# Strassen block products for a quarter of the contraction in fourteen pairs of column chunks

**Profiler page.** One profiled execution on the slowest core, in us unless ns is written; L12 is line 12 of the kernel. 1 busy time (PEld: TensorE's weight loads), 2 busy tenths in 40 slices (PEclk: granted clock), 3 DMA queues, 4 the chain that ended last, 5 costly groups with the idle time before them and its releaser, 6 DMA issues.

```text
span 1046.8 us, 13654 instructions
## 1 busy us (share of the span) xinstructions
PE 1037.1 (99%) x4718; PEld 862.3 (82%) x4718; DVE 630.2 (60%) x791; ACT 485.9 (46%) x563; POOL 180.9 (17%) x271
## 2 busy tenths in 40 slices
PE   9999999999999999999999999999999999999997
PEld 7899888888788888888888888888888888888886
DVE  7455455555576445665666575656656567666455
ACT  7544444444453444454444543344446545444443
POOL 0101111111103200222232231223220010111003
PEclk9999999999999999999999999999999999999999
DMA  9868766666666666777777777788877557777653
GB/s 341 268 176 260 213 191 192 192 199 198 187 188 190 194 197 193 220 228 220 219 222 227 216 214 219 205 246 234 269 213 229 200 192 231 231 268 262 212 191 141
DMA packets 113706, 227.35 MB, mean 217 GB/s; under 512 B 9928, under 2 KB 16096, under 8 KB 113280
## 3 DMA queue, kind: packets, MB, share of 16 engines
q1 hardware_dynamic: 103680, 202.54, 63.1%
q0 software_dynamic: 9840, 23.75, 7.9%
q10 hardware_dynamic: 144, 0.52, 0.1%
HBM read 213.66 MB, written 13.12 MB: 217 GB/s over the span
## 4 chain that ended last, share of the span: by engine, by line
PE 96%; DVE 1%; DMA 1%; ACT 1%; issue 0%; SPq 0%; DVEq 0%; ACTq 0%
PE psum L1174 31%; PE psum L1175 31%; PE psum L1176 31%; DMA early<-started 1%; PE psum L1203 0%; PE psum L1207 0%; PE psum L1199 0%; PE psum L1295 0%; PE psum L1250 0%; DVE wl L766 0%; PE psum L1324 0%; PE psum L1249 0%; PE psum L1286 0%; PE psum L1285 0%; PE psum L1294 0%
## 5 line engine op out<-in xcount | busy, mean ns | idle before, releaser
L766 DVE TENSOR_TENSOR wl<-raw,wh 128x1024 fp32r<-128x1024 f32 (+1 forms) x368 | 445.6, 1212 | 382.1 <-ACT wh L521 380.6
L521 ACT CAST wh<-raw 128x1024 fp32r<-128x1024 f32 (+1 forms) x368 | 381.9, 1038 | 528.8 <-PE psum L1176 520.2
L1174 PE MATMUL psum<-wh,hh 128*128 128x512 f32 (+1 forms) x1276 | 495.7, 388 | 0.2 <-DVE keep L775 0.2
L1176 PE MATMUL psum<-wh,hl 128*128 128x512 f32 (+1 forms) x1276 | 491.1, 385 | 0.0
L1175 PE MATMUL psum<-wl,hh 128*128 128x512 f32 (+1 forms) x1276 | 491.0, 385 | 0.0
L1174 PEld LDWEIGHTS psum<-wh,hh 128*128 128x128 f32 x1276 | 239.5, 188 | 51.2 <-issue 3.5
L1176 PEld LDWEIGHTS psum<-wh,hl 128*128 128x128 f32 x1276 | 239.5, 188 | 46.3
L1175 PEld LDWEIGHTS psum<-wl,hh 128*128 128x128 f32 x1276 | 239.5, 188 | 45.8
L1174 PE MATMUL psum<-wh,yh 128*128 128x512 f32 x192 | 74.7, 389 | 0.0
L1175 PE MATMUL psum<-wl,yh 128*128 128x512 f32 x192 | 74.7, 389 | 0.0
L1176 PE MATMUL psum<-wh,yl 128*128 128x512 f32 x192 | 74.7, 389 | 0.0
(11 more groups left out here) (169 smaller groups left out, 492.0 us busy)
## 6 DMA issues: line engine op xcount, KB each, us to landing
raw<-w_in SPq DMA_DIRECT2D x264, 512.0 KB, 3.8
raw<-w_o SPq DMA_DIRECT2D x32, 512.0 KB, 3.8
raw<-w_in SPq DMA_DIRECT2D x24, 368.0 KB, 3.3
raw<-p_c SPq DMA_DIRECT2D x16, 512.0 KB, 3.7
raw<-p_a SPq DMA_DIRECT2D x16, 512.0 KB, 4.1
raw<-p_b SPq DMA_DIRECT2D x16, 512.0 KB, 4.5
early<-started SPq DMA_DIRECT2D x6, 768.0 KB, 10.1
keep<-x SPq DMA_DIRECT2D x8, 256.0 KB, 5.7
```

What stands on the lines that cost most here:

```text
L521: act.copy(wh[:, slot, 0:width], raw[:, slot, 0:width]).then_inc(high_split, 1)
L766: dve.tensor_tensor(wl[:, slot, 0:width], raw[:, slot, 0:width], wh[:, slot, 0:width].bitcast(F32), ALU.subtract).then_inc(low_split, 1)
L1174: pe.matmul(into, h, w_h[:, j], start=start, stop=False)
L1176: mm = pe.matmul(into, l, w_h[:, j], start=False, stop=stop)
```

**Old kernel.**

- time, median of 3 runs: 1049.28 us (1049.22 to 1049.36)
- the profiled execution's span: 1046.8 us
- TensorE matmul busy: 1037.1 us, 99% of the span, 4718 instructions
- VectorE busy: 630.2 us, 60%
- ScalarE busy: 485.9 us, 46%
- GpSimd busy: 180.9 us, 17%
- HBM: 217 GB/s over the span

**Reference program.**

```python
def reference(x, norm_g, w_in, a_ws, a_b, b_conv, p_a, p_b, p_c, w_o, rel_bias, final_g):
    h = rmsnorm(x, norm_g[0])
    proj = jnp.einsum('bsd,de->bse', h, w_in[0])          # 256 x 2048 @ 2048 x 18512
    (a_u, a_v, a_z, b_bg, b_cg, b_x, b_z, c_q, c_k, c_v, c_z,
     i_q, i_k, i_w, g_a, g_b, g_c) = split_columns(proj)
    y_a = spatial_gating(a_u, a_v, a_ws[0], a_b[0]) * jax.nn.silu(a_z)
    y_b = short_gated_conv(b_bg, b_cg, b_x, b_conv[0]) * jax.nn.silu(b_z)
    y_c = dsa_attention(c_q, c_k, c_v, i_q, i_k, i_w, rel_bias, topk) * jax.nn.silu(c_z)
    m = (jax.nn.sigmoid(g_a) * (y_a @ p_a[0]) + jax.nn.sigmoid(g_b) * (y_b @ p_b[0])
         + jax.nn.sigmoid(g_c) * (y_c @ p_c[0]))
    return rmsnorm(x + m @ w_o[0], final_g)
```

**Patch.** Of the chunks of `w_in`, 28 form 14 pairs of 1024 columns. In each pair the first 512 rows of the contraction are taken as a 2 x 2 block matrix (row blocks of 256, column chunks of 512), and the two token tiles as the other one; seven block products (P, U, W, Q, Z, V, R) in Strassen's scheme take the place of eight. Token sums are made once (`mixed`); sums of weight blocks are made in place in `raw` for every pair, and the products are combined on VectorE as they leave PSUM. The other 1536 rows of each chunk are multiplied as before (the plain operands). A pair has 19 operands through the ring: 7 of 6 matmuls and 12 of 12 matmuls. The scaling of the rows by the norm moves from the evacuation to the tokens, which are split a second time before the first pair, and the side steps are placed by the table `AFTER`. Loads go through six slots in place of four.

The diff, cut to its core (the steps between the operands keep their content and are left out; the first `split_pair` is ScalarE's, the second VectorE's):

```diff
--- before.py
+++ after.py
...
-PHASE1 = [(C_Z, 2)]
-PHASE2 = [(C_Q, 6), (B_G, 2)]
-PHASE3 = [(B_C, 2)]
-PHASE4 = [(B_X, 4)]
-PHASE5 = [(A_Z, 2), (A_U, 4), (G_B + 2 * N, 2)]
-PHASE6 = [(G_C, 4), (G_A, 4)]
-PHASE7 = [(G_B, 2)]
...
+PAIRS = 14
+PAIR_COLS = (C_Q, C_Q + 2 * N, C_Q + 4 * N, B_G, B_C, B_X, B_X + 2 * N, A_Z, A_U, A_U + 2 * N,
+             G_B + 2 * N, G_C + 2 * N, G_A, G_A + 2 * N)
+PLAIN_COLS = (G_C, G_C + N, G_B, G_B + N)
...
+OPS = 19
+LOADS = 16
+DEEP = 6
+OP_P, OP_U, OP_W, OP_Q, OP_Z, OP_V, OP_R = 0, 1, 2, 3, 4, 5, 8
+PLAIN = (6, 7, 9, 10, 11, 12, 13, 14, 15, 16, 17, 18)
+LAST_X, FIRST_Y, LAST_Y = 12, 13, 18
...
+AFTER = (1, 3, 5, 6, 7, 8, 9, 10, 11, 12, 13, 14, 15, 16, 17, 18)
...
+        sum_a, sum_d, sum_c, sum_e, sum_b = (psum[:, i] for i in range(5))
+        side = [psum[:, 5 + i] for i in range(3)]
...
+            sp.wait_ge(sq_done, 2 * T)
+            for p in range(PAIRS):
+                for i in range(LOADS):
+                    x, k0 = load_place(i)
+                    at = LOADS * p + i
+                    if at >= 2:
+                        sp.wait_ge(low_split, raw_free(at))
+                    slot, _ = load_turn(at)
+                    sp.dma_start(raw_of(at).rearrange("p (k c) -> p k c", k=KS),
+                                 w_in_v[:, k0:k0 + KS, PAIR_COLS[p] + x * N:PAIR_COLS[p] + (x + 1) * N]).then_inc(raw_loaded[slot], 16)
...
+            def split_pair(p, o):
+
+                n = FIRST + OPS * p + o
+                act.wait_ge(sub_used, n - RING + 1)
+                first = LOADS * p
+                if o in (OP_U, OP_W, OP_Z, OP_V):
+                    act.wait_ge(sums_ready, 4 * p + 1 + (OP_U, OP_W, OP_Z, OP_V).index(o))
+                    src = raw_of(first + (1 if o == OP_V else 0))
+                else:
+                    at = first + load_of(o)
+                    act.wait_ge(*loaded(at))
+                    src = raw_of(at)
+                act.copy(wh[:, n % RING], src).then_inc(high_split, 1)
+
...
+                    if o == LAST_X:
+                        act.wait_ge(tile0_done, CH2 + 2 * p + 1)
+                        act.wait_ge(part_ready, 3 * p + 2)
+                        act.copy(pair_out(p, 0, 0), sum_a).then_inc(evac[0], 1)
+                    split_next(p, o)
+                    if o == OP_P:
+                        if PAIR_COLS[p] == A_Z:
+                            act.wait_ge(gate_step, 1)
+                        act.copy(pair_out(p, 0, 0), sum_a).then_inc(kept_a, 1)
...
+            def split_pair(p, o):
+                n = FIRST + OPS * p + o
+                first = LOADS * p
+                dve.wait_ge(high_split, n + 1)
+                src = raw_of(first + (0 if o in (OP_U, OP_W, OP_Z) else 1 if o == OP_V else load_of(o)))
+                dve.tensor_tensor(wl[:, n % RING], src, wh[:, n % RING].bitcast(F32), ALU.subtract).then_inc(low_split, 1)
+                b11, b12, b22, b21 = (raw_of(first + i) for i in range(4))
+                if o == OP_P:
+                    dve.wait_ge(*loaded(first + 1))
+                    dve.wait_ge(low_split, n + 1)
+                    dve.tensor_tensor(b11, b12, b11, ALU.subtract).then_inc(sums_ready, 1)
+                elif o == OP_U:
+                    dve.wait_ge(*loaded(first + 2))
+                    dve.wait_ge(low_split, n + 1)
+                    dve.tensor_tensor(b11, b22, b11, ALU.subtract).then_inc(sums_ready, 1)
+                elif o == OP_W:
+                    dve.wait_ge(*loaded(first + 3))
+                    dve.wait_ge(low_split, n + 1)
+                    dve.tensor_tensor(b11, b21, b11, ALU.subtract).then_inc(sums_ready, 1)
+                elif o == OP_Q:
+                    dve.wait_ge(sums_ready, 4 * p + 3)
+                    dve.tensor_tensor(b12, b22, b12, ALU.subtract).then_inc(sums_ready, 1)
...
+            def mix_tokens(i):
+                a11, a12, a21, a22 = (scaled_of(k, KS)[:, :, t * P:(t + 1) * P] for t in range(T) for k in (0, KS))
+                if i == 0:
+                    dve.wait_ge(scaled_ready, 2 * KS)
+                    dve.tensor_tensor(mixed[:, 0], a21, a22, ALU.add).then_inc(mixed_ready, 1)
+                    dve.wait_ge(mixed_ready, 1)
+                    dve.tensor_tensor(mixed[:, 1], mixed[:, 0], a11, ALU.subtract).then_inc(mixed_ready, 1)
+                else:
+                    dve.tensor_tensor(mixed[:, 2], a11, a21, ALU.subtract).then_inc(mixed_ready, 1)
+                    dve.wait_ge(mixed_ready, 2)
+                    dve.tensor_tensor(mixed[:, 3], a12, mixed[:, 1], ALU.subtract).then_inc(mixed_ready, 1)
...
+            for p in range(PAIRS):
+                for o in range(OPS):
+                    for x, g in visits_at(o):
+                        visit(2 * p + x, g)
+                    done = FIRST + OPS * p + o + 1
+                    u2, u3, v22 = pair_out(p, 1, 0), pair_out(p, 0, 1), pair_out(p, 1, 1)
+                    if o == OP_W:
+                        dve.wait_ge(kept_a, p + 1)
+                        dve.wait_ge(sub_used, done)
+                        dve.tensor_tensor(u2, sum_b, pair_out(p, 0, 0), ALU.add).then_inc(part_ready, 1)
+                    elif o == OP_V:
+                        if PAIR_COLS[p] == G_C + 2 * N:
+                            dve.wait_ge(qk_spilled, 64 * HEADS)
+                            dve.wait_ge(logit_done, HEADS)
+                        dve.wait_ge(sub_used, done)
+                        dve.tensor_tensor(u3, sum_b, pair_out(p, 0, 0), ALU.add).then_inc(part_ready, 1)
+                        dve.wait_ge(part_ready, 3 * p + 2)
+                        dve.tensor_tensor(v22, sum_c, u3, ALU.add).then_inc(part_ready, 1)
+                    elif o == LAST_X:
+                        dve.wait_ge(sub_used, done)
+                        dve.wait_ge(part_ready, 3 * p + 3)
+                        dve.tensor_tensor(u3, sum_d, u3, ALU.add).then_inc(evac[1], 1)
+                    elif o == LAST_Y:
+                        dve.wait_ge(tile0_done, CH2 + 2 * p + 2)
+                        dve.tensor_tensor(u2, sum_c, u2, ALU.add).then_inc(evac[0], 1)
+                        dve.wait_ge(sub_used, done)
+                        dve.tensor_tensor(v22, sum_e, v22, ALU.add).then_inc(evac[1], 1)
+                    split_next(p, o)
...
+            def terms(dst, slot, k, high, low, start=False, stop=False):
+                w_h, w_l = (w[:, slot].rearrange("p (k c) -> p k c", k=KS) for w in (wh, wl))
+                for j in range(KS):
+                    pe.matmul(dst, high[j], w_h[:, j], start=start and j == 0, stop=False, skip_group_check=True)
+                    pe.matmul(dst, high[j], w_l[:, j], start=False, stop=False, skip_group_check=True)
+                    mm = pe.matmul(dst, low[j], w_h[:, j], start=False, stop=stop and j == KS - 1, skip_group_check=True)
+                return mm
+            def tokens(k0, t):
+                return [[w[:, k0 + j, t * P:(t + 1) * P] for j in range(KS)] for w in (hh, hl)]
+            def mixed_tokens(i):
+                return [[w[:, i, j] for j in range(KS)] for w in (mixed_h, mixed_l)]
+            def pair_operand(p, o):
+                n = FIRST + OPS * p + o
+                slot = n % RING
+                pe.wait_ge(low_split, n + 1)
+                if o in PLAIN:
+                    i = PLAIN.index(o)
+                    x, k0 = i // 6, 2 * KS + i % 6 * KS
+                    if p == 0 and x == 0:
+                        pe.wait_ge(again_low, 5 + k0 // KS)
+                    if o == FIRST_Y:
+                        pe.wait_ge(evac[1], CH2 + 2 * p)
+                    end = o in (LAST_X, LAST_Y)
+                    mm = terms((sum_a, sum_c)[x], slot, k0, *tokens(k0, 0), stop=end)
+                    if end:
+                        mm.then_inc(tile0_done, 1)
+                    mm = terms((sum_d, sum_e)[x], slot, k0, *tokens(k0, 1), start=o == FIRST_Y, stop=end)
+                elif o == OP_P:
+                    if p == 0:
+                        pe.wait_ge(again_low, 4 + KS)
+                    pe.wait_ge(evac[0], CH2 + max(2 * p - 1, 0))
+                    mm = terms(sum_a, slot, 0, *tokens(0, 0), start=True, stop=True)
+                elif o == OP_U:
+                    pe.wait_ge(evac[0], CH2 + 2 * p)
+                    mm = terms(sum_c, slot, 0, *mixed_tokens(0), start=True, stop=True)
+                elif o == OP_W:
+                    if p >= 1:
+                        pe.wait_ge(part_ready, 3 * p)
+                    mm = terms(sum_b, slot, 0, *mixed_tokens(1), start=True, stop=True)
+                elif o == OP_Q:
+                    pe.wait_ge(kept_a, p + 1)
+                    mm = terms(sum_a, slot, KS, *tokens(KS, 0))
+                elif o == OP_Z:
+                    pe.wait_ge(evac[1], CH2 + max(2 * p - 1, 0))
+                    mm = terms(sum_d, slot, KS, *tokens(KS, 1), start=True)
+                elif o == OP_V:
```

(274 more changed lines are left out.)

308 lines of the change are left out of this document (145 added, 163 removed).

**Predicted.** TensorE was taken to bound the changed stage, waiting on VectorE's serial chain at joints: 45 us of waits minus 19 us saved gives 26 us slower than 1049.3 us, 1075 us, range 1042 to 1096 us; chance of slower 0.73.

**After the run.** Run time went up by 4.1%.

The kernel takes 1091.86 us (median, 1090.73 to 1093.64) against 1049.32 us before: a ratio of 1.0407, 95% interval 1.0392 to 1.0422, or 42.5 us slower.

The account below looks back on a forecast made before the run.

Parts of the forecast that it names:

- 84 matmuls fewer, 19 us: In the fourteen pairs: 186 matmuls instead of 192 per pair, 0.226 us each, saving 19 us if TensorE never waits.
- VectorE's load fits, some 36 of 42 us: Per pair, VectorE gains splits, weight sums and evacuations, about 10.7 us, and in total still fits: some 36 of 42 us.
- A chain of 17.5 us from the last plain operands to the sixth product, TensorE has 15.0 us for it, so 2.5 us plus about 1 us for side steps per joint, 45 us in all: At thirteen joints: ten VectorE operations, three casts, three PSUM additions outlast three plain operands and five products; TensorE waits 3.5 us each.
- the 1 us for side steps: At each joint: attention, indexer and convolution steps standing in VectorE's order within the chain add about 1 us of TensorE waiting.
- The forecast of 26 us: Whole kernel: 45 us of waits at thirteen joints less 19 us of saved matmuls, so 26 us slower.

**Why the prediction was right.**

The forecast was 1075 us, slower, through waits at the joints between pairs; the kernel took 1091.9 us against 1049.3 us. The main cause of the measured outcome: at every joint, where one pair ends and the next begins, the seven block products are short on TensorE, while their operands come out of one serial chain on VectorE (split, weight sum, ScalarE's cast, next split). TensorE waited 39 us there, in thirteen joints. With the weight sums cut to 8 of their 1024 columns, so that most of each sum is left out, and nothing else changed the kernel took 1037.4 us, 54 us less than the change and 12 us less than before. With the same VectorE work added back away from the joints it still took 1037.1 us, so it is the place of the work and not its amount.

- "84 matmuls fewer, 19 us": the trace has 84 fewer starts, 0.227 us apart as before. With the chain shortened, 12 us of the 19 came through.
- "VectorE's load fits, some 36 of 42 us": right, 37 of 45 us in one window; 39 of 45 did no harm when placed elsewhere. The 36 us came from adding 10.7 us per pair to some 25 us out of a window of 40 us; scaled to a pair of 43.4 us it is about 38 us, which still fits.
- "A chain of 17.5 us from the last plain operands to the sixth product, TensorE has 15.0 us for it, so 2.5 us plus about 1 us for side steps per joint, 45 us in all": the chain was right, 17.0 us at one joint from the start of its first split to the end of the addition that the sixth product needs, side steps included, and the size was nearly right, 38.9 us or 3.0 us per joint. Where it showed was not: TensorE stopped at the second product, because the evacuation that frees its PSUM bank stood behind the third product's split and sum, and, but for one joint, not at the sixth. With only this evacuation moved ahead of that split the kernel took 1072.1 us, 19.7 us less than the change; the waits fell to 30.2 us, 2.3 us per joint, and now stood at the later products. So the chain alone makes about the 2.5 us of the sum, and that 3.5 us came near 3.0 us is in part luck: the 1 us for side steps had no row behind it, and the place of the evacuation, which the sum did not have, costs 0.7 us per joint.
- Missing from the sum: the clock. After half of the waits the next distances between matmuls were 0.43 us, nearly twice the usual (6 to 8 of them at a joint, 13 at the first pair), 10.7 us in all. With 11 useless matmuls put into the wait at each of the thirteen joints the kernel took 1081.1 us, 10.8 us less than the change.
- Also missing: the way into the first pair. Its chain runs beside the second split of the tokens, and TensorE waited 3.9 us there (1.7 us with the sums cut to 8 columns); together with a slower start (2.9 us later at the last indexer matmul, for a reason that was not tested) that is 7 us.

Balance: -19.0 + 38.9 + 10.7 + 3.9 + 2.9 = 37.4 us of 42.5 us. Of the remaining 5 us some 3 us are distances of 0.31 or 0.56 us in place of 0.227 us, most of them right behind a wait, and 1 us is two short waits behind the last pair; about 1 us is open. The forecast of 26 us fell short by the terms that it put at nothing, the clock and the first pair above all.

**What to carry to other kernels.**

When a scheme trades TensorE work for preparation on other engines, compare not the totals but the longest serial chain of preparation with TensorE's time between the moment the ring lets the chain begin and the moment its result is needed; here an estimated 17.5 us stood against 15.0 us while VectorE had room overall. Look also for an evacuation that stands behind the chain in its engine's order: moving one ahead gave back 19.7 us, but most of the waiting passed to the next products, and it went only when the sums were all but taken out of the chain. Letting the chain begin earlier, by a deeper ring, was not tried. And price short idles on TensorE above their length, because the matmuls behind them may run at the lower clock; here 10.7 us came on top of 39 us.

**What the runs showed of the hardware.**

The TensorE clock fell behind waits of 2.4 us, but not behind each: after the wait of 2.37 us that ended at 156.80 us the matmuls were 0.43 us apart and the granted clock was 0.50, after one of the same length that ended at 205.33 us they were 0.23 us apart almost at once and the granted clock was 1.00. A longer wait does not settle it: of two waits of 3.22 us, the one that ended at 395.57 us was followed by the lower level and the one that ended at 349.48 us was not. Of the thirteen waits before the second product and the one at the first pair, seven were followed by it. Matmuls of 512 columns in a row are 0.427 us apart at the lower level and 0.227 us at the full one, apart from those at a step between the levels or right behind a wait. The granted clock of 0.50 and 1.00 is that of the two levels, 1.2 and 2.4 GHz. "TensorE: Matmul & The Clock Gate" in the Trainium skill, under "What's actually happening", says the same, that the clock is either full or half and that idling brings the half rate; the trace agrees with its granted clocks of 1.00 and 0.50.
